# Gated delta rule in 64 by 64 blocks on quarter tiles of TensorE, in a fused two-layer decoder trunk

**Profiler page.** How to read it: one execution, slowest core, us unless ns; L and a number is a source line. 1 busy time by engine, 2 the same in 40 slices (tenths; PEclk the granted TensorE clock), 3 DMA queues, 4 the chain that set the end, 5 groups by cost and what they waited for, 6 DMA issues and landing times.

```text
span 1242.0 us, 17237 instructions
## 1 busy us (share of the span) xinstructions
PE 1152.0 (93%) x7154; PEld 819.8 (66%) x7154; DVE 534.3 (43%) x1039; ACT 407.7 (33%) x748; POOL 65.8 (5%) x32
## 2 busy tenths in 40 slices
PE   5999989999896999999879999899998969999995
PEld 5998689988854444444379976899888444444442
DVE  3572685533935111111256627855448441111114
ACT  3445544433712111111234446444354121111111
POOL 0000052000100000000000001420001000000000
PEclk9999999988996999999979998999999969999998
DMA  7541511211677799999924423211144959999993
GB/s 264 203 139 43 203 69 69 69 69 69 218 312 316 291 426 427 429 425 426 415 79 160 154 85 136 69 69 69 69 170 140 402 205 415 428 427 427 430 428 150
DMA packets 62355, 291.63 MB, mean 235 GB/s; under 512 B 3741, under 2 KB 6085, under 8 KB 41285
## 3 DMA queue, kind: packets, MB, share of 16 engines
q1 hardware_dynamic: 61701, 286.32, 57.9%
q10 hardware_dynamic: 576, 4.19, 0.8%
HBM read 289.45 MB, written 1.05 MB: 234 GB/s over the span
## 4 chain that ended last, share of the span: by engine, by line
PE 84%; DVE 6%; ACT 3%; DMA 3%; issue 2%; POOL 1%; SPq 0%; POOLq 0%; DVEq 0%; ACTq 0%
PE bank L1006 17%; PE bank L641 9%; PE bank L652 9%; PE bank L656 9%; PE bank L1043 8%; PE bank L585 6%; PE bank L591 4%; DMA W<-in_w_in 3%; PE bank L852 3%; PE bank L954 2%; PE bank L842 1%; PE bank L955 1%; PE bank L982 1%; PE bank L781 1%; ACT w_hi L1140 1%
## 5 line engine op out<-in xcount | busy, mean ns | idle before, releaser
L656 PE MATMUL bank<-xh,W_lo 128*128 128x256 f32 (+1 forms) x1056 | 152.2, 283 | 0.0
L656 PEld LDWEIGHTS bank<-xh,W_lo 128*128 128x128 f32 (+1 forms) x1056 | 136.7, 188 | 1.0
L1006 PE MATMUL bank<-gdn_body,mv 128*64 128x512 f32 x384 | 126.2, 593 | 1.7 <-DVE mv L1867 0.8
L1488 DVE TENSOR_TENSOR W_lo<-W,hi_front 128x1024 fp32r<-128x1024 f32 x62 | 74.2, 1223 | 81.4 <-ACT hi_front L1140 81.0
L1488 DVE TENSOR_TENSOR W_lo<-W,w_hi 128x1024 fp32r<-128x1024 f32 (+3 forms) x102 | 97.8, 975 | 18.9 <-ACT w_hi L1140 17.6
L641 PE MATMUL bank<-xh,w_hi 128*128 128x256 f32 (+2 forms) x624 | 98.5, 296 | 3.0 <-ACT w_hi L1140 3.0
L1006 PE MATMUL bank<-W,mv 128*64 128x512 f32 x288 | 97.8, 592 | 0.0
L652 PE MATMUL bank<-xl,w_hi 128*128 128x256 f32 (+2 forms) x624 | 93.1, 286 | 3.5 <-POOL xl L1975 3.5
L1859 DVE SCALAR_TENSOR_TENSOR zs<-bank,slot_w,zs 128x512 f32<-128x512 f32 x16 | 12.0, 751 | 180.3 <-PE bank L1006 180.3
L641 PEld LDWEIGHTS bank<-xh,w_hi 128*128 128x128 f32 (+2 forms) x624 | 83.0, 189 | 5.9 <-issue 4.2
L1140 ACT ACTIVATE w_hi<-W 128x1024 fp32r<-128x1024 f32 (+3 forms) x102 | 80.4, 804 | 18.1 <-PE bank L652 18.1
(11 more groups left out here) (296 smaller groups left out, 1844.9 us busy)
## 6 DMA issues: line engine op xcount, KB each, us to landing
W<-in_w_in SPq DMA_DIRECT2D x22, 2048.0 KB, 7.8
gdn_body<-in_w_gate SPq DMA_DIRECT2D x12, 2048.0 KB, 15.2
gdn_body<-in_w_up SPq DMA_DIRECT2D x12, 2048.0 KB, 18.2
W<-in_w_down SPq DMA_DIRECT2D x12, 2048.0 KB, 21.8
gdn_body<-in_w_down SPq DMA_DIRECT2D x12, 2048.0 KB, 20.4
W<-in_w_gate SPq DMA_DIRECT2D x10, 2048.0 KB, 18.4
W<-in_w_up SPq DMA_DIRECT2D x8, 2048.0 KB, 18.3
W<-in_w_branch SPq DMA_DIRECT2D x6, 2048.0 KB, 8.4
```

What stands on the lines that cost most here:

```text
L656: mm = pe.matmul(o, lo[:, k, :], a_hi[:, k, :], start=False, stop=k == w_rows(j) - 1)
L1006: mm = pe.matmul(o[CAP * odd:CAP * odd + CAP, :], xgT[:, k, CAP * odd:CAP * odd + CAP], w[odd][:, k, :], start=k == 0, stop=k == DK - 1)
L1488: dve.tensor_tensor(lo_half(i), piece_of_w(i), hi_half(i).bitcast(F32), ALU.subtract).then_inc(ev["lo_made"], 1)
```

**Starting point.**

| | before |
|---|---|
| median of 3 | 1241.94 us (1239.5 to 1246.57) |
| profiled execution, time / span | 1243.9 / 1242.0 us |
| mean granted TensorE clock | 0.958 |
| TensorE busy | 1152.0 us, 93% |
| VectorE busy | 534.3 us, 43% |
| ScalarE busy | 407.7 us, 33% |
| GpSimd busy | 65.8 us, 5% |
| HBM traffic | 234 GB/s over the span |

**Task.**

```python
GDN_HEADS = 4; GDN_DK = 128; GDN_DV = 128; GDN_CHUNK = 64

gc = jnp.cumsum(to_chunks(g[..., None])[..., 0], axis=-1)
diff = gc[..., :, None] - gc[..., None, :]
decay = jnp.where(tril, jnp.exp(jnp.where(tril, diff, 0.0)), 0.0)
kk = jnp.einsum('bhnid,bhnjd->bhnij', k, k)
lower = jnp.where(strict, bt * kk * decay, 0.0)
rhs = jnp.concatenate([v * bt, k * bt * jnp.exp(gc)[..., None]], axis=-1)
sol = lax.linalg.triangular_solve(lower, rhs, left_side=True, lower=True, unit_diagonal=True)
u, w = sol[..., :DV], sol[..., DV:]
a_intra = jnp.einsum('bhnid,bhnjd->bhnij', q, k) * decay
...
def step(state, inp):
    u_i, w_i, qd_i, kd_i, a_i, gl_i = inp
    v_new = u_i - jnp.einsum('bhck,bhkv->bhcv', w_i, state)
    o_i = jnp.einsum('bhck,bhkv->bhcv', qd_i, state) + jnp.einsum('bhcs,bhsv->bhcv', a_i, v_new)
    state = state * gl_i[..., None, None] + jnp.einsum('bhck,bhcv->bhkv', kd_i, v_new)
    return state, o_i
...
o = rms_norm(o, out_norm) * jax.nn.silu(z)
```

**Change tried.** The block diagonal matrices of 128 by 128 become blocks of 64 by 64: head and chunk pair p lies in columns 64p to 64p+63 of one bank, the even chunk in partitions 0 to 63 and the odd one in 64 to 127. `blocks` issues 16 products for a step where two half steps issued 8; each uses rows r to r+63 and output partitions r to r+63. The copies and vector operations on these matrices cover 128 by 512 elements where they covered 128 by 1024. The part of the new values that does not depend on the state (uu) is computed for all chunks before the chain; only the product with the state (vn) is left in it. The output is formed with tokens in partitions (oq, oa), its mean square is summed by VectorE along the row, and it is scaled and then transposed (tg). The five masked copies of the lower matrix have a place each and no longer wait for one another, the gate projections are no longer held back, and the decayed query and the mask by GpSimd are gone.

```diff
-    groups = [["gn0", "gn1", "gn2", "gn3"], ["gcc"], ["gcb0", "gcb1"], ["gbt0", "gbt1"], ["kk0", "kk1"],
-              ["kq0", "kq1"], ["tk0", "tk1"], ["tv0", "tv1"], ["tx0", "tx1"]]
+    groups = [["gn0", "gn1", "gn2", "gn3"], ["gcc"], ["gcb"], ["gbt"], ["kk"], ["kq"], ["tk0", "tk1"], ["tv0", "tv1"], ["tx"]]
     for s in LEVELS[1:]:
-        groups.append([f"t1_{s}_0", f"t1_{s}_1"])
-        groups.append(([f"xd_{s}_0", f"xd_{s}_1"] if s < LEVELS[-1] else []) + [f"yd_{s}_0", f"yd_{s}_1"])
-    groups.append(["wt0", "wt1"])
-    for n in range(4):
-        groups.append([f"vn{n}"])
-        groups.append([f"ot{n}"] + ([f"su{n}"] if n < 3 else []))
-    groups.append(["gr0", "gr1"])
+        groups.append([f"t1_{s}"])
+        groups.append(([f"xd_{s}"] if s < LEVELS[-1] else []) + [f"yd_{s}"])
+    groups += [["wt0", "wt1"], ["uu0", "uu1"], ["su0"], ["vn1"], ["su1"], ["oq0", "oa0"], ["vn2"], ["su2"], ["vn3"], ["oq1", "oa1"]]
...
-    late = []
     for i in range(n):
         for seq in (groups, att, gates):
             for step in seq[i * len(seq) // n:(i + 1) * len(seq) // n]:
-
-                if seq is gates and int(step[0][4:]) >= 16 and f"yd_{LEVELS[-1]}_1" not in out:
-                    late.append(step)
-                else:
-                    while late and seq is gates:
-                        out += late.pop(0)
-                    out += step
-    assert not late
-
+                out += step
     out.remove("gate23")
-    out.insert(out.index("gr0"), "gate23")
+    out.insert(out.index("oa1") + 1, "gate23")
+    out.insert(out.index("gate23"), "tg0")
...
+        LT, AT, DEC, T1 = part(0, 8, GC), part(512, 8, GC), part(5632, 8, GC), part(6656, 8, GC)
+        CT = [None] + [part(1024 + 512 * n, 8, GC) for n in range(5)]
+        RK, WT = part(3584, 8, P), part(4608, 2, 512)
+        gB, bB = part(6144, 8, GC), part(4608, 8, GC)
+        o_tok, o_dec, o_sq = part(1024, TT, 512), part(2048, TT, 512), part(0, 1, 512)[:, 0, :]
...
-        vn = mq[:, 0:2, :].rearrange("p a b -> p (a b)")
-        state = mq[:, 2:4, :].rearrange("p a (b c) -> p (a b) c", c=P)
+        state = [mq[:, 2 * n:2 * n + 2, :].rearrange("p a (b c) -> p (a b) c", c=P) for n in range(3)]
...
+                def blocks(o, operands):
+
+                    for p in range(8):
+                        for r in (0, GC):
+                            a, b = operands(p, slice(r, r + GC))
+                            mm = pe.matmul(o[r:r + GC, p * GC:(p + 1) * GC], a, b, start=True, stop=True)
+                    return mm
...
+                    elif name == "tx":
+                        pe.wait_ge(ev["y_first"], since("y_first") + 1)
+                        mm = blocks(o, lambda p, c: (Y[c, p, :], ident[c, c]))
+                    elif name.startswith("t1_"):
+                        n = LEVELS.index(int(name[3:]))
+                        pe.wait_ge(ev["ct_ready"], since("ct_ready") + n)
+                        landed(pe, "tx" if n == 1 else f"xd_{LEVELS[n - 1]}")
+                        mm = blocks(o, lambda p, c: (CT[n][c, p, :], X[c, p, :]))
+                    elif name[:3] in ("xd_", "yd_"):
+                        n = LEVELS.index(int(name[3:]))
+                        landed(pe, f"t1_{name[3:]}")
+                        if n > 1:
+                            landed(pe, f"yd_{LEVELS[n - 1]}")
+                        a, b = (Y, T1) if name[0] == "x" else (T1, Y)
+                        mm = blocks(o, lambda p, c: (a[c, p, :], b[c, p, :]))
+                    elif name == "wt0":
+
+                        landed(pe, f"yd_{LEVELS[-1]}")
+                        landed(pe, "tk1")
+                        landed(pe, "tk0")
+                        o2 = claim(pe, "wt1")
+                        for p in range(8):
+                            for b, r in ((o, 0), (o2, GC)):
+                                mm = pe.matmul(b[:, p * GC:(p + 1) * GC], RK[r:r + GC, p, :], Y[r:r + GC, p, :], start=True, stop=True)
+                                if p == 7:
+                                    mm.then_inc(full("wt1" if r else "wt0"), 1)
+                        return
+                    elif name.startswith("uu"):
                         t = int(name[2:])
+                        landed(pe, "tv0")
+                        landed(pe, "tv1")
                         for h in range(GH):
+                            for r in (0, GC):
+                                mm = pe.matmul(o[r:r + GC, h * P:(h + 1) * P], Y[r:r + GC, 4 * t + h, :], RV[r:r + GC, 4 * t + h, :],
+                                               start=True, stop=True)
+                    elif name.startswith("su"):
+                        n = int(name[2:])
+                        t, r = n // 2, GC * (n % 2)
+                        landed(pe, f"vn{n}" if n else "uu0")
                         for h in range(GH):
+                            mm = pe.matmul(o[:, h * P:(h + 1) * P], KD[r:r + GC, 4 * t + h, :], U[r:r + GC, t, h * P:(h + 1) * P],
+                                           start=True, stop=True)
+                    elif name.startswith("vn"):
+
+                        n = int(name[2:])
+                        t, r = n // 2, GC * (n % 2)
+                        landed(pe, f"wt{n % 2}")
+                        landed(pe, f"su{n - 1}")
                         for h in range(GH):
                             p = 4 * t + h
+                            mm = pe.matmul(o[r:r + GC, h * P:(h + 1) * P], WT[:, n % 2, p * GC:(p + 1) * GC], state[n - 1][:, h, :],
+                                           start=True, stop=True)
+                    elif name.startswith("oq"):
                         t = int(name[2:])
+                        landed(pe, f"su{2 * t}")
+                        if t:
+                            landed(pe, "su1")
                         for h in range(GH):
+                            for r in (0, GC):
+                                n = 2 * t + r // GC
+                                if n:
+                                    mm = pe.matmul(o[r:r + GC, h * P:(h + 1) * P], cv[:, h, n * GC:(n + 1) * GC], state[n - 1][:, h, :],
+                                                   start=True, stop=True)
+                    elif name.startswith("oa"):
+                        t = int(name[2:])
+                        landed(pe, "kq")
+                        landed(pe, f"uu{t}")
+                        landed(pe, f"vn{2 * t + 1}")
+                        if t:
+                            landed(pe, "vn2")
                         for h in range(GH):
+                            for r in (0, GC):
+                                mm = pe.matmul(o[r:r + GC, h * P:(h + 1) * P], AT[r:r + GC, 4 * t + h, :],
+                                               U[r:r + GC, t, h * P:(h + 1) * P], start=True, stop=True)
+                    elif name.startswith("tg"):
+                        t = int(name[2:])
+                        pe.wait_ge(ev["on_ready"], since("on_ready") + (t + 1))
                         for h in range(GH):
+                            mm = turn(o[:, h * P:(h + 1) * P], o_tok[:, t, h * P:(h + 1) * P])
...
-                        if c == 16:
-
-                            arrived(act, f"yd_{LEVELS[-1]}_1")
-                            landed(act, f"xd_{LEVELS[-2]}_1")
...
-                        elif c == 22:
-
-                            landed(act, "ot3")
-                            landed(act, "su2")
-                            act.activation(EGC[:, :, :].rearrange("p (a b) c -> p a (b c)", b=2), oT[1],
-                                           ACT.Square).then_inc(ev["osq_ready"], 1)
...
+                output_rstd(1)
+                output_hi(0)
+                make_hi(*range(PIECE[J_BR, 0], PIECE[J_BR, 4 * P]))
...
-                            landed(dve, "kk0")
-                            landed(dve, "kk1")
+                        landed(dve, "kk")
+                        link(dve.tensor_tensor(T1, LT, masks8(level(0)), ALU.mult))
+                        for r in (0, GC):
+                            ins = dve.tensor_tensor(Y[r:r + GC], ident[r:r + GC, r:r + GC].unsqueeze(1).broadcast_to([GC, 8, GC]),
+                                                    T1[r:r + GC], ALU.subtract)
+                        ins.then_inc(ev["y_first"], 1)
...
+                    elif name.startswith("vn"):
+                        n = int(name[2:])
+                        t, r = n // 2, GC * (n % 2)
+                        if n < 3:
+
+                            landed(dve, f"su{n - 1}")
+                            link(dve.tensor_tensor(state[n], state[n - 1], rows4(g_last[:, 4 * (n - 1):4 * n]), ALU.mult))
+                        landed(dve, f"uu{t}")
+                        dve.tensor_tensor(U[r:r + GC, t, :], U[r:r + GC, t, :], o[r:r + GC, :], ALU.subtract).then_inc(free(name), 1)
+                        if n == 3:
+                            output_scale(0)
```

(153 more changed lines are left out.)

176 lines of the change are left out of this document (30 added, 146 removed).

**Estimate beforehand.** TensorE's product time was taken to bound the mixed stage. Solve steps 7 to 8, chain 6 and first-inverse wait 3 make 16 to 17 us a layer; less 4 to 5, net 12, 24 in all: 1218 us, range 1190 to 1252.

**After the run.** The edit saved 3.6% of the run time.

The new kernel takes 1197.49 us (1195.89 to 1198.73), before 1241.9 us: ratio 0.9637, 95% interval 0.9607 to 0.9668, 44 us less. The forecast was 1218 us in a range of 1190 to 1252.

A forecast was written before the change was run, and what follows sets the result against it.

The forecast's parts named there:

- TensorE limits the stage, and a product's price decides: Mixed stage: TensorE's steps follow almost without a gap, so how long its products take is what counts.
- A solve step would cost 1.5 us instead of 1.9: Solve: about 20 steps a layer of 16 quarter products, 1.5 us each where 1.9, saving 7 to 8 us a layer.
- between full overlap and none: Solve steps: they halve only if two quarters run at the same time; short products are not cheaper by themselves; estimate 1.5 us.
- The way to a slower kernel: Solve: quarters do not overlap, 3 to 4 us a step, and the clock falls oftener; about 1275 us; slower 0.16.
- The chain's outputs at 0.36 us a product would become cheaper: Chunk chain: outputs alternating 64 and 128 rows, vn and norm take about 18 us; new steps 11 to 12, 6 less.
- The clock would fall oftener, if anything: Mixed stage: clock, 0.50 in the chain, falls oftener as products fill less array; part of the about 1275 us case, slower 0.16.
- the sum itself: Mixed stages: 16 to 17 us a layer gained, 4 to 5 come back, net 12 a layer, 24 in all.
- The wait at the first inverse would mostly go, 3 us: First inverse: TensorE's 3.8 us wait for VectorE mostly goes because those operations are halved, 3 us.
- 4 to 5 us a layer would come back, since a level has no second half to cover its copies and the norm ends the stage serially: Mixed stage: one-step levels leave copies uncovered and the norm ends serially, giving back 4 to 5 us a layer.
- The experts only start earlier: Experts behind the mixed stage: they just start earlier.
- the step price: Solve: 1.5 us a step where it was 1.9, so 7 to 8 us a layer saved.
- the give-back: Mixed stage: some 4 to 5 us a layer come back from uncovered copies and the serial norm.

**Why the prediction was right, and what it mis-sized.**

The main cause: TensorE was the limit of the mixed stage, and the change shortens its products there, above all because two quarter products work at the same time. With only the order changed, so that all products of one quarter stand before those of the other, the new kernel takes 1219.8 us instead of 1197.5: half of the 44 us gained hangs on the pairing in these steps alone. With the state-free part of the new values put back into the chain it takes 9.5 us more, and with the output products alternating between 64 and 128 rows 8.2 us more. The remainder, which no run isolates, holds a clock that fell less, the output norm in its new form and a shorter wait at the first inverse.

The forecast, 24 us less in a range of 1190 to 1252 us, had the direction and the main mechanism; the gain was nearly twice as large, because most of its terms were too small and a gain in clock was missing from it. That 1197.5 us lies inside the range owes something to the range's width.

- **TensorE limits the stage, and a product's price decides.** Right. The two mixed stages with their branches gave 44.8 of the 46.9 us of the span; VectorE and ScalarE lost 8 and 11 us of work, and doing the quarters in turn, which leaves all of their operations as they are, gave back half of the gain. The parts of the change not tried alone (gate projections no longer held back, masked copies with a place each) change none of its products, so they act on it through its waits and the order of steps; the waits fell by 2.4 us in layer 1's stages, from 7.0 to 4.6.
- **A solve step would cost 1.5 us instead of 1.9.** The mechanism was right, the size was not. A step takes 1.08 us from its start to the next one's, 1.70 before, and 19 steps a layer are that cheap; one, wt, is not: 16 products with 64 rows and 128 columns of weights take 1.93 us, 1.70 before. Summed from start to start, the 19 steps took 32.6 us a layer and now take 19.9 (tx, the transposed copy of the first inverse, was 0.87 us of that before and is 1.08 now). With wt that is a gain of 12.5 us a layer, where 7 to 8 were forecast. The 1.9 of the forecast was itself the length of a row, which reaches over the start of the next one. The forecast had placed itself between full overlap and none because old products with 64 moving columns cost 0.24 to 0.27 us. Those load 128 columns of weights; a product with 64 of both takes 0.114 us alone and 0.067 us paired. The way to a slower kernel, in which unpaired steps take 3 to 4 us, is ruled out: unpaired, a step takes 1.82 us.
- **The chain's outputs at 0.36 us a product would become cheaper.** Right: all outputs of a layer take 4.1 us, 9.1 before. The forecast took this and the rest of the chain as 6 us a layer; the rows give 5.0 for the outputs, 1.8 for the new values and 1.0 for the norm, 7.8. What it did not see is that the price belongs to the change of rows and not to the short product. In the kernel before, the same eight products take 1.87 us when the two kinds are grouped and 2.71 when they alternate; in the new one, output products of 128 moving columns take 5.77 us for sixteen when alternated and 2.05 when grouped, of which a part is the lost pairing. The Trainium skill (TensorEngine Tiling (Array Packing), Key Properties) says that a change of the tiling mode drains TensorE; the traces agree, at 0.13 to 0.14 us a product.
- **The clock would fall oftener, if anything.** This was the argument for a slower kernel; the sum itself held no term for the clock. It went the other way. The clock of the mixed stages rose from 0.95 and 0.96 to 0.99 and 0.98, worth about 9 us that the sum did not hold. In the kernel before, grouping the output products alone keeps the clock at 0.99 in both stages and makes the kernel 14 us faster, of which the products themselves are 5. Yet alternating the outputs in the new kernel leaves the clock at 1.00 in the chain, and so does the alternation that comes with the state-free part put back. So in the old chain the falls, three in layer 1 and one in layer 2, hang on the alternating outputs, but alternating alone does not bring them. The shapes of the alternating products differ between the two kernels, and no run varies that alone: what else is needed stays open. Some 3 us of what the old kernel lost lie at the start of layer 2's stage, and their cause is open too.
- **The wait at the first inverse would mostly go, 3 us.** Less than forecast: the wait fell from 3.8 to 1.9 us in layer 1 and from 3.2 to 1.9 in layer 2.
- **4 to 5 us a layer would come back, since a level has no second half to cover its copies and the norm ends the stage serially.** Wrong in its mechanism. A level is now one step without a second half, but the gate projections and attention steps between cover its copies: in the solve TensorE waits for none of them, and the wait at the start of the branches is 1.7 us, where it was 1.5 us before. A similar amount came back another way. The terms measured above (12.5 for the steps, 7.8 for the chain, 1.3 to 1.9 for the wait) make 22 us a layer, and without the clock the stages gained about 18. Most of the difference is at borders between steps: the last part of a gate projection takes 1.05 us to the next start before a step whose weights have 64 rows or 64 columns and 0.96 us before one of 128 by 128, and the first attention product takes 0.32 us behind the former and 0.22 behind the latter. In layer 1's stage 22 gate projections now meet such a border where 4 did, and 15 attention steps where 3 did, an estimated 3 us a layer from these counts and prices.
- **The experts only start earlier.** Right: 408.0 and 406.9 us from the output projection to the next layer.

The steps of the sum that missed are thus the step price (7 to 8 us a layer forecast, 12.5 measured), the chain (6 forecast, 7.8 measured), the give-back, which came as some 4 us a layer, mostly at borders and not as waits, and the clock, which was counted for a slower kernel only and gave some 9 us. The wait at the first inverse gave 1 to 2 us a layer less than forecast.

That the state-free part left the chain matters by product time, not by dependence: put back, it makes the kernel 9.5 us slower with no new wait of TensorE, since its 64-row products then have no partner and alternate with 128-row ones, at 0.36 us each instead of 0.12.

**What to carry to other kernels.**

Where TensorE is the limit and block diagonal matrices fill half of the array or less, put the blocks on quarters and let neighbours in the order use different rows and columns; check that a step really takes the paired time, because the same products in another order cost 1.7 times as much. Keep products with different row counts in groups, also across banks, and count about 0.1 us for each border between weights of 128 by 128 and weights with 64 rows or columns. Size a small product by one with the same weight columns and rows, not by the nearest short one, and look at the granted clock of the stage before and after.

**What the runs showed of the hardware that was not expected.**

- Two 64 by 64 products on diagonal quarters that write different partitions of the same bank overlap: 16 take 1.08 us, and 1.82 us in turn.
- Products with 64 rows, 128 columns of weights and 64 moving columns pair too when neighbours use different row halves and banks: 0.12 us each, where four in the same row half take 0.94 us. Yet that gains nothing over the 128-row form: 16 take 1.93 us, where eight of the block diagonal form took 1.70 us.
- A change between 64 and 128 rows makes a product of 64 moving columns and one of 128 cost the same 0.36 us.
- A border to weights with 64 columns costs about as much as one to weights with 64 rows, also where the row count stays 128: the last part of a gate projection takes 1.04 us before a step with 128 by 64 weights, 1.05 before one with 64 by 64 and 0.96 before one with 128 by 128.
